# The context on two cores instead of three, the latent grid on six, and loads cut to the rows that a core looks at

## The edit

The context goes to two cores (0 and 4), 64 tokens each instead of 43 (or 42). The latent grid goes to six, with two narrow bands (6 columns) on the cores behind the context cores and four of 13. The tokens that a core computes, counted from the constants and `core_tokens` (layer 0, with its margin, plus layer 1):

| core | 0 | 1 | 2 | 3 | 4 | 5 | 6 | 7 |
|---|---|---|---|---|---|---|---|---|
| before | 128+43 | 108+48 | 128+43 | 108+48 | 128+42 | 108+48 | 108+56 | 109+56 |
| after | 128+64 | 84+24 | 104+52 | 112+52 | 128+64 | 84+24 | 112+52 | 105+52 |

`row_order` is unchanged, so it packs cores 1 and 5 now. Beside this, x, layer 0's attention bias (latent cores) and the cached keys and values (latent cores) are loaded by indirect DMAs on GpSimd with a table of row numbers (`rows`, filled by `row_numbers`), into tiles set to zero before; rows that a core does not look at are skipped. Context cores skip the bias and the cache entirely.

```diff
-CTX_AT = (0, 2, 4)
-COLUMNS = {6: (0, 14), 1: (14, 12), 3: (26, 12), 5: (38, 12), 7: (50, 14)}
+CTX_AT = (0, 4)
+COLUMNS = {2: (0, 13), 3: (13, 13), 1: (26, 6), 5: (32, 6), 6: (38, 13), 7: (51, 13)}
...
+        def picked(tile, table, column, sem):
+            pool.indirect_dma_start(tile, None, table, bass.IndirectOffsetOnAxis(ap=rows[0:tile.shape[0], column:column + 1], axis=0),
+                                    bounds_check=table.shape[0] - 1, oob_is_err=False).then_inc(sem, 16)
+        G.memset(xs[:], 0.0).then_inc(xs_clr.sem, 1)
+        pool.wait_ge(rows_ld.sem, 16)
+        pool.wait_ge(xs_clr.sem, 1)
+        for b in range(NBK[0]):
+            picked(xs[:, b], x_n, ROWS_X + b, x_ld.sem)
         G.memset(gring[:], 0.0).then_inc(ring_clr.sem, 1)
...
-            pool.dma_start(ckT[:].rearrange("p c m -> p (c m)"), ck_t[l]).then_inc(mix_ld.sem, 16)
-            pool.dma_start(cv[:], cv_n[l]).then_inc(mix_ld.sem, 16)
             pool.dma_start(pool_blk[:], pool_t[l]).then_inc(mix_ld.sem, 16)
-            pool.dma_start(bias[0:NCT[l], :, 0:NKEY[l]], bias_n[l, 0:NCT[l], :, 0:NKEY[l]]).then_inc(bias_ld.sem, 16)
...
+            G.memset(ckT[:], 0.0).then_inc(mix_clr.sem, 1)
+            G.memset(cv[:], 0.0).then_inc(mix_clr.sem, 1)
+            pool.wait_ge(mix_clr.sem, mix_clr.at(l, 2))
+            picked(ckT[:].rearrange("p c m -> p (c m)"), ck_t.rearrange("l p n -> (l p) n"), ROWS_CACHE + l, mix_ld.sem)
+            picked(cv[:], cv_n.rearrange("l p n -> (l p) n"), ROWS_CACHE + l, mix_ld.sem)
...
+            if l == 0:
+                G.memset(bias[:, :, 0:P], 0.0).then_inc(mix_clr.sem, 2)
...
+                for h in range(NH):
+                    picked(bias[:, h, 0:NKEY[0]], bias_n, ROWS_BIAS + h, bias_ld.sem)
+            else:
+                pool.dma_start(bias[0:NCT[1], :, 0:NKEY[1]], bias1_n).then_inc(bias_ld.sem, 16)
...
+        act.dma_start(rows[:], rows_n).then_inc(rows_ld.sem, 16)
         act.dma_start(vec[:], vecs).then_inc(vec_ld.sem, 16)
-        act.dma_start(xs[:], x_n).then_inc(x_ld.sem, 16)
...
+def row_numbers(core):
+    plan = core_tokens(core)
+    context = core in CTX_AT
+    out = np.full((P, NROWS), SKIPPED, np.uint32)
...
+        wanted = (token >= 0) & looked_at[np.maximum(token, 0)]
+        out[wanted, ROWS_X + b] = (b * P + p)[wanted]
+    if not context:
+        wanted = np.array(plan["need0"])
+        for h in range(NH):
+            out[wanted, ROWS_BIAS + h] = (h * P + p)[wanted]
+        for l in range(DEPTH):
+            out[:, ROWS_CACHE + l] = l * P + p
...
```

More of the change, by code:

```diff
@@ L72 @@
 V_B, V_G1, V_G2, V_PS, V_CONV, NVEC = 0, 48, 56, 64, 66, 72
+ROWS_X, ROWS_BIAS, ROWS_CACHE, ROWS_STORE = 0, NBK[0], NBK[0] + NH, NBK[0] + NH + DEPTH
+NROWS = ROWS_STORE + 5 * DEPTH
+SKIPPED = 1 << 20
 CONSTS = {}
@@ L78 @@
                   ("sel1", NSEG[1]), ("own1", NCT[1]), ("rows0", NCT[0]), ("back0", NCT[0]), ("rows1", NCT[1]), ("mask0", NSEG[0]), ("mask1", NSEG[1]), ("rcnt0", 2 * NCT[0]), ("rcnt1", 2 * NCT[1]),
-                  ("iota", TOPK), ("eps", 1), ("cached", 1), ("skip0", 1), ("skip1", 1), ("store", 5 * DEPTH)):
+                  ("iota", TOPK), ("eps", 1), ("cached", 1), ("skip0", 1), ("skip1", 1)):
     CONSTS[_name] = (NCONST, _n)
@@ L155, in then, with build @@
         self.eng.wait_ge(self.sem, self.n)
-def build(nc, x_n, c_row, fg_row, vecs, ada_t, in_t, out_t, q_t, sk_t, uv, bias_n, pool_t, ck_t, cv_n, consts,
+def build(nc, x_n, rows_n, c_row, fg_row, vecs, ada_t, in_t, out_t, q_t, sk_t, uv, bias_n, bias1_n, pool_t, ck_t, cv_n, consts,
           y_n, k_t, v_n):
@@ L179, in build @@
     stat = at("stat", [P, 32])
-    store = at("store", [P, 5 * DEPTH], U32)
+    rows = at("rows", [P, NROWS], U32)
     xs = at("xs", [P, NBK[0], D])
@@ L254, in build @@
     kvi_rdy = S("kvi_rdy")
+    rows_ld, xs_clr, mix_clr = S("rows_ld"), S("xs_clr"), S("mix_clr", 4)
     x_ld, c_ld, vec_ld, cst_ld, fg_ld = S("x_ld"), S("c_ld"), S("vec_ld"), S("cst_ld"), S("fg_ld")
-    mix_ld, bias_ld, cached_rdy, sk_ld = S("mix_ld", 48), S("bias_ld", 16), S("cached_rdy", 1), S("sk_ld", 16)
+    mix_ld, bias_ld, cached_rdy, sk_ld = S("mix_ld", 48), S("bias_ld", 16 * NH), S("cached_rdy", 1), S("sk_ld", 16)
     w_ld = [S(f"w_ld{i}") for i in range(WR)]
@@ L379, in _ @@
         G = nc.gpsimd
+        chain = Chain(pool, pool_ch)
+        def picked(tile, table, column, sem):
[6 more added lines that the diff above has]
+            picked(xs[:, b], x_n, ROWS_X + b, x_ld.sem)
         G.memset(gring[:], 0.0).then_inc(ring_clr.sem, 1)
-        chain = Chain(pool, pool_ch)
         for l in range(DEPTH):
@@ L387, in _ @@
                 pool.wait_ge(ada_used.sem, 2 * len(ADA_NORM1) - 4)
-            pool.dma_start(ckT[:].rearrange("p c m -> p (c m)"), ck_t[l]).then_inc(mix_ld.sem, 16)
-            pool.dma_start(cv[:], cv_n[l]).then_inc(mix_ld.sem, 16)
             pool.dma_start(pool_blk[:], pool_t[l]).then_inc(mix_ld.sem, 16)
-            pool.dma_start(bias[0:NCT[l], :, 0:NKEY[l]], bias_n[l, 0:NCT[l], :, 0:NKEY[l]]).then_inc(bias_ld.sem, 16)
-            if l:
-                pool.wait_ge(sc_mm.sem, sc_mm.at(0, GROUPS[0]))
-                pool.dma_start(sk[:].rearrange("p h k -> p (h k)"), sk_t[l]).then_inc(sk_ld.sem, 16)
             if l == 0:
@@ L399, in _ @@
                 pool.wait_ge(vec_ld.sem, 16)
-            G.tensor_scalar(bias[0:NCT[l], :, NKEY[l]:KEYS[l]], ident[0:NCT[l]].unsqueeze(1).to_broadcast([NCT[l], NH, PAST]),
-                            0.0, const("cached")[0:NCT[l]], ALU.mult, ALU.add).then_inc(cached_rdy.sem, 1)
+            G.memset(ckT[:], 0.0).then_inc(mix_clr.sem, 1)
[3 more added lines that the diff above has]
+            picked(cv[:], cv_n.rearrange("l p n -> (l p) n"), ROWS_CACHE + l, mix_ld.sem)
+            masked = bias[0:NCT[l], :, P:KEYS[l]]
+            last = G.tensor_scalar(masked, ident[0:NCT[l], 0:1].unsqueeze(1).to_broadcast([NCT[l], NH, KEYS[l] - P]),
+                                   0.0, const("cached")[0:NCT[l]], ALU.mult, ALU.add)
+            last.then_inc(cached_rdy.sem, 1)
+            if l == 0:
+                G.memset(bias[:, :, 0:P], 0.0).then_inc(mix_clr.sem, 2)
+                pool.wait_ge(mix_clr.sem, mix_clr.at(l, 4))
+                pool.wait_ge(cached_rdy.sem, cached_rdy.at(l, 1))
+                for h in range(NH):
+                    picked(bias[:, h, 0:NKEY[0]], bias_n, ROWS_BIAS + h, bias_ld.sem)
+            else:
+                pool.dma_start(bias[0:NCT[1], :, 0:NKEY[1]], bias1_n).then_inc(bias_ld.sem, 16)
+                pool.wait_ge(sc_mm.sem, sc_mm.at(0, GROUPS[0]))
+                pool.dma_start(sk[:].rearrange("p h k -> p (h k)"), sk_t[l]).then_inc(sk_ld.sem, 16)
             c, w = SEG_C[l], SEG_W[l]
@@ L448, in _ @@
             last.then_inc(conv_rdy.sem, 1)
-            if l == 0:
-                chain.then(G.tensor_copy(store[:], const("store")))
             for c in range(4):
                 pool.indirect_dma_start(k_t.rearrange("l c p m -> (l c p) m"),
-                                        bass.IndirectOffsetOnAxis(ap=store[:, 5 * l + c:5 * l + c + 1], axis=0),
+                                        bass.IndirectOffsetOnAxis(ap=rows[:, ROWS_STORE + 5 * l + c:ROWS_STORE + 5 * l + c + 1], axis=0),
                                         kT[:, c, 0:TCTX], None, bounds_check=DEPTH * 4 * P - 1, oob_is_err=False) \
@@ L459, in _ @@
             pool.indirect_dma_start(v_n.rearrange("l m c -> (l m) c"),
-                                    bass.IndirectOffsetOnAxis(ap=store[:, 5 * l + 4:5 * l + 5], axis=0),
+                                    bass.IndirectOffsetOnAxis(ap=rows[:, ROWS_STORE + 5 * l + 4:ROWS_STORE + 5 * l + 5], axis=0),
                                     vN[:, 0], None, bounds_check=DEPTH * P - 1, oob_is_err=False).then_inc(kv_st.sem, 16)
@@ L1031, in _ @@
             if l == 0:
-                dve.wait_ge(x_ld.sem, 16)
+                dve.wait_ge(x_ld.sem, 32)
             for b in range(NBK[l]):
@@ L1067, in _ @@
                     if n == 0:
-                        dve.wait_ge(bias_ld.sem, bias_ld.at(l, 16))
+                        dve.wait_ge(bias_ld.sem, bias_ld.at(l, 16 if l else 16 * NH))
                         dve.wait_ge(cached_rdy.sem, cached_rdy.at(l, 1))
@@ L1295, in core_constants @@
         put(f"skip{l}", np.where(needed, l * EXPERTS, 2 * DEPTH * EXPERTS)[:, None])
-    for l in range(DEPTH):
-        first = [P * (4 * l + c) for c in range(4)] + [P * l] if core == CTX_AT[0] else [8 * DEPTH * P] * 5
-        out[:, CONSTS["store"][0] + 5 * l:CONSTS["store"][0] + 5 * l + 5] = np.arange(P)[:, None] + np.array(first)
     put("eps", np.full((P, 1), EPS))
@@ L1301, in core_constants @@
     put("iota", np.tile(np.arange(TOPK), (P, 1)))
+    return out
+def row_numbers(core):
+    plan = core_tokens(core)
+    context = core in CTX_AT
+    out = np.full((P, NROWS), SKIPPED, np.uint32)
+    p = np.arange(P)
+    looked_at = np.zeros(plan["length"] + 1, bool)
```

(27 more changed lines are left out.)

## The program it belongs to

```python
def _layer(x, mods, params, attend):
    sh1, sc1, gt1, sh2, sc2, gt2 = mods              # silu(c) @ w_ada + b_ada
    h = _rmsnorm(x, g1) * (1 + sc1) + sh1
    a_in, a_b, a_c, p_in, q, k, v = split(h @ w_in_l)
    y_attn, ctx_kv = attend(q, k, v)   # latent: a window of 16 columns, all 4 rows, and 128 cached keys
    y = concatenate([_short_conv(a_in, a_b, a_c), _multi_pool(p_in), y_attn])
    x = x + gt1 * (y @ w_out_l)
    h = _rmsnorm(x, g2) * (1 + sc2) + sh2
    x = x + gt2 * _peer(h, wq_l, sk_l, u_l, v_l)
    return x, ctx_kv

def _peer(x, w_q, sub_keys, u, v):
    ...            # 8 heads, the best 16 of 128 x 128 experts each: 128 experts a token
    h = gelu(einsum('tkd,td->tk', u[experts], x))
    return einsum('tk,tkd->td', gates * h, v[experts])
```

## Where the time went without the edit

| | us | MB moved | mean GB/s |
|---|---|---|---|
| median of 3 runs | 846.26 (844.21 to 846.72) | | |
| the profiled execution, its own time | 850.25 | | |
| its span, slowest core (7) | 848.4 | 277.05 | 327 |
| span of core 0 (context) | 846.8 | 284.38 | 336 |
| span of core 1 (latent) | 838.5 | 267.61 | 319 |

### Profiler output for the unedited kernel

The page is one execution under the profiler, slowest core; times in us unless marked ns, Lnnn a source line. Parts: engine busy times, 40 slices in busy tenths (PEclk is TensorE's granted clock), DMA queues, the critical chain, the costliest instruction groups (busy, mean ns, idle before and its releaser), DMA issues.

```text
span 848.4 us, 7629 instructions; the slowest of 8 cores (838.5 to 848.4 us)
## 1 busy us (share of the span) xinstructions
PE 625.4 (74%) x2268; PEld 317.6 (37%) x2268; DVE 500.3 (59%) x1189; ACT 281.2 (33%) x800; POOL 296.2 (35%) x272
## 2 busy tenths in 40 slices
PE   1499988769788787877767777778878656666774
PEld 0468877544243333322222222367755201011110
DVE  3723692827575676767666544442844566657745
ACT  1210231324343343534343433411322343424333
POOL 4100093143334343444434352200751443334430
PEclk9988999798999999999999999987978775556576
DMA  8999999999999999999999999999999999999994
GB/s 269 334 342 344 339 320 338 326 319 341 344 339 323 336 335 335 332 340 337 333 332 332 332 324 331 308 334 344 291 341 332 295 344 339 340 327 341 346 325 178
DMA packets 43035, 277.05 MB, mean 327 GB/s; under 512 B 8689, under 2 KB 8817, under 8 KB 9714
## 3 DMA queue, kind: packets, MB, share of 16 engines
q0 software_dynamic: 29152, 177.77, 61.8%
q1 hardware_dynamic: 13408, 96.74, 34.1%
q10 hardware_dynamic: 434, 2.06, 0.8%
HBM read 304.57 MB, written 1.31 MB: 361 GB/s over the span
## 4 chain that ended last, share of the span: by engine, by line
DMA 50%; PE 27%; DVE 9%; issue 5%; ACT 5%; POOL 2%; another core or an unknown queue 1%; SPq 1%; POOLq 0%; DVEq 0%; PEldq 0%; ACTq 0%
DMA gring_mix<-in_uv_dram,idx 24%; DMA gring<-in_uv_dram,idx 20%; PE ps L550 8%; PE ps L721 8%; DMA wring<-in_ada_t_dram 4%; PE ps L679 3%; PE ps L648 2%; DVE wring L931 2%; DMA wring<-in_in_t_dram 2%; PE ps L579 2%; DVE gring L1162 2%; DVE gring_mix L1162 1%; ACT diag L896 1%; ACT wgt L892 1%
## 5 line engine op out<-in xcount | busy, mean ns | idle before, releaser
L721 PE MATMUL ps<-gring,diag 128*128 128x512 f32 (+1 forms) x480 | 234.3, 752 | 88.5 <-ACT diag L896 88.4
L1162 DVE CUSTOM_DVE_ANT_0 gring<-gring,h 128x1024 f32<-128x1024 f32 x120 | 147.4, 1229 | 136.8 <-DMA gring<-in_uv_dram,idx 136.7
L479 POOL DMA_INDIRECT gring<-in_uv_dram,idx x120 | 136.4, 1137 | 215.0 <-PE ps L721 168.7
L721 PE MATMUL ps<-gring_mix,diag 128*128 128x512 f32 (+1 forms) x288 | 132.7, 721 | 50.7 <-ACT diag L896 49.9
L721 PEld LDWEIGHTS ps<-gring,diag 128*128 128x128 f32 (+1 forms) x480 | 68.3, 194 | 250.6 <-ACT diag L896 200.3
L931 DVE CUSTOM_DVE_ANT_0 wring<-wring,c_b 128x1024 f32<-128x1024 f32 x96 | 116.2, 1238 | 53.6 <-DMA wring<-in_ada_t_dram 53.1
L890 ACT ACTIVATE act_h<-hid 128x1 f32<-128x1 f32 x192 | 38.9, 203 | 305.5 <-DVE hid L1162 305.3
L1162 DVE CUSTOM_DVE_ANT_0 gring_mix<-gring_mix,h 128x1024 f32<-128x1024 f32 x72 | 88.3, 1226 | 63.7 <-DMA gring_mix<-in_uv_dram,idx 63.5
L479 POOL DMA_INDIRECT gring_mix<-in_uv_dram,idx x72 | 82.8, 1150 | 109.7 <-PE ps L721 101.4
L721 PEld LDWEIGHTS ps<-gring_mix,diag 128*128 128x128 f32 (+1 forms) x288 | 39.7, 187 | 138.3 <-ACT diag L896 110.3
L550 PE MATMUL ps<-hT,wring 128*128 128x128 f32 (+4 forms) x512 | 79.1, 313 | 4.4 <-DMA wring<-in_in_t_dram 1.9
(11 more groups left out here) (151 smaller groups left out, 560.2 us busy)
## 6 DMA issues: line engine op xcount, KB each, us to landing
wring<-in_ada_t_dram SPq DMA_DIRECT2D x48, 1024.0 KB, 14.1
wring<-in_in_t_dram SPq DMA_DIRECT2D x20, 1024.0 KB, 23.3
wring<-in_q_t_dram SPq DMA_DIRECT2D x16, 1024.0 KB, 11.4
wring<-in_out_t_dram SPq DMA_DIRECT2D x8, 1024.0 KB, 12.3
sk<-in_sk_t_dram POOLq DMA_DIRECT2D x2, 1024.0 KB, 15.8
gring<-in_uv_dram,idx POOLq DMA_INDIRECT x120, 16.4
gring_mix<-in_uv_dram,idx POOLq DMA_INDIRECT x72, 16.5
xs<-in_x_n_dram ACTq DMA_DIRECT2D x1, 1024.0 KB, 16.6
```

Source lines behind the costliest of these rows:

```text
L479: pool.indirect_dma_start(slot(R)[0:NROW[l]], None, uv, bass.IndirectOffsetOnAxis(ap=idx[0:NROW[l], r:r + 1], axis=0), bounds_check=DEPTH ...
L721: last = mm(sums(l, half), diag[0:n_row, R % DIAGS, 0:n_own], slot(R)[0:n_row, D + half * 512:D + (half + 1) * 512], start=r == 0, stop=r ...
L1162: V.tensor_tensor_reduce(slot(R)[0:n_row, 0:D], slot(R)[0:n_row, 0:D], h2[0:n_row], 1.0, 0.0, ALU.mult, ALU.add, hid[0:n_row, r:r + 1]).th ...
```

## On the chip

Change in run time: -0.95%.

| | before | after |
|---|---|---|
| median of 5 runs, us | 846.26 (844.21 to 847.01) | 838.09 (835.30 to 840.39) |
| ratio to the kernel before, 95% interval | | 0.9905 [0.9887, 0.9924] |
| profiled execution, its own time, us | 850.25 | 840.39 |
| span of the slowest core, us | 848.4 (core 7) | 838.6 (core 3) |
| MB moved, cores 0 + 1 | 284.38 + 267.61 = 552.0 | 303.78 + 216.50 = 520.3 |

What follows compares the result with a forecast made beforehand. The prediction took DMA gathers of expert rows as the bound, neighbouring cores sharing about 672 GB/s. Core 0 summed to 831 us, the other pairs' heavier cores to about 836 in span; forecast 836 us, 8 in 10 between 820 and 860.

Steps and rivals of the forecast that it cites:

- The two cores of a pair share one limit near 672 GB/s: While a context core and its neighbour gather, their summed rate stays almost constant, limited near 672 GB/s.
- The third window that the prediction read: Layer 1 before the change: cores at 336 + 316 GB/s, the neighbour using 0.77 of its engine time.
- A core's own limit near 400 GB/s: Any one core's DMA tops out near 400 GB/s, from 316 GB/s at 0.77 engine time, about 410 at full use.
- The neighbour's idle engines leave its bandwidth to the context core: Neighbour gathering 84 rows instead of 108 takes about 290 GB/s in layer 0, leaving core 0 about 383, then 400.
- The sum for core 0, 831 us: Core 0's whole time: 172 us to the gathers, 365, about 104, 180 and a tail of 10, giving 831 us.
- The start: Core 0 up to its first gathers: 172 us, the loads left out being worth some 7.
- Layer 0 from the first gather on: Core 0's layer-0 gathers: 140 MB at 383 GB/s in 365 us.
- The weights between the layers: Core 0's weight loads between layer 0 and layer 1: about 104 us.
- Layer 1 with the tail: Core 0's last 72 MB at 400 GB/s in 180 us, then a tail of 10 us.
- The loads left out: Skipped loads at the start: 2.5 MB less on a context core, worth some 7 us; 0.5 MB on the others' heavier core.
- The heavier core of the other pairs: Keeps 164 tokens, as core 6 had at 842.5 us; about 836 us in span, setting the end nearly level with context cores.
- The way to the other side: Context core has its own limit near 350 GB/s, so 304 MB take about 890 us; slower was given 0.22.

## Afterwards

### Why the prediction was right, and which terms were off

The prediction was 836 us, between 820 and 860, faster with 0.70; the kernel took 838.09 us, 0.9905 [0.9887, 0.9924] of before. **The main cause is the new placement of the tokens, which cuts the traffic of each pair of neighbouring cores, 552 to 520 MB for cores 0 and 1 and 553 to 544 for cores 6 and 7, and leaves the pair's bandwidth to its busier core.** With the placement alone, the loads as they were, the kernel took 838.38 us, 0.9913 [0.9889, 0.9936] of before. With the loads alone it took 845.54 us, 0.9994 [0.9978, 1.0011].

Point by point:

- *The two cores of a pair share one limit near 672 GB/s.* Held. Before, cores 0 and 1 moved 342 + 329 GB/s in the middle of layer 0; after, 397 + 277. (The third window that the prediction read, in layer 1, fits less well: 336 + 316, where the neighbour took less and core 0 did not take more.) With four cores made to gather no expert rows, core 3, whose neighbour was one of them, moved 420 GB/s instead of 340 and ended at 761.8 us instead of 838.6, its own work unchanged (one execution). The Trainium skill, HBM Reference, Specifications, says that the two cores of a domain share its bandwidth, that a core streaming alone measures about 425 GB/s, and that with both streaming each gets about 358. This case agrees on the sharing and on the core alone (421); two cores together stayed below the page's figure, at about 337 each.
- *A core's own limit near 400 GB/s.* A little low: core 0 moved 421 GB/s at full share in layer 1, with its neighbour at 159 and also with its neighbour silent.
- *The neighbour's idle engines leave its bandwidth to the context core; it should take 290 GB/s, and core 0 383.* Held: 277 to 284 in the windows between 180 and 480 us, and 373 to 397. The packing of the neighbour's needed rows onto few DMA engines carries this. With those rows spread over all engines, bytes unchanged, core 0 fell to 349 GB/s and the kernel took 899.64 us, 1.0585 [1.053, 1.0639] of before.
- *The sum for core 0, 831 us.* Measured 831.9 in the profiled execution, but so close a sum is luck: its terms miss in opposite directions. The start took 170 us, not 172. Layer 0 from the first gather on took 374, not 365: in its last 30 us core 0 moved 330 to 348 GB/s, when core 1 had gone on to its weights. The weights between the layers took 107, not 104. Layer 1 with the tail took 180, not 190, since the limit is 421 and not 400.
- *The loads left out (rows of x, bias and cache that a core does not look at) are worth some 7 us at the start of core 0, and 0.5 MB on the latent cores.* This is the step that failed. The bytes were right (2.6 MB less on core 0, 0.45 on core 7), the worth in time was not. With the loads alone the kernel gained nothing that can be measured, and core 0 ended at 841.8 us on average, 842.3 before. Core 0's gathers did begin at 175.7 us before and at 170.2 after, as if the loads had done it; but with the placement alone, the loads as they were, they began at 169.5. The new loads also start x later: its load waits for the table of row numbers, and VectorE waits 10.6 us for it. It cost the sum little, as its start term of 172 us held only 4 of the 7.
- *The heavier core of the other pairs gains only what its partner leaves, and sets the end with the context cores, about 836 us in span.* Held: core 6 ended at 830.6 to 836.1 us and core 3 at 828.8 to 838.6, beside 831.3 to 834.5 for core 0. These pairs lost only 1.5 to 1.7% of their bytes, cores 0 and 1 5.7%.
- *The way to the other side, a limit of the context core near 350 GB/s of its own.* Excluded: 397 and 421 GB/s.

What stays open: with its neighbour silent core 0 still ended at 835.6 us. It began the gathers of layer 1 9 us ahead of the kernel after and lost 13 us from there to the end. About 7 of them are its last gather, which took 21.5 us instead of 14.9, most of that with one DMA engine of sixteen still moving rows. Why one engine falls behind the others, and where the rest went, is not shown.

### What to carry to other kernels

Where DMA bounds a kernel on several cores, add up the rates of neighbouring cores in the same window: if the sum stays where the parts move, balance the work of the pair and not of the core, up to what one core reaches alone. A core with more bytes than any before may then end earlier. Which DMA engines hold the rows is part of that balance: a neighbour whose rows lie on few engines takes less of the shared bandwidth. And try a load left out by itself before counting its bytes as time: here 2.6 MB less on a core moved its end by nothing that could be measured.

### What the runs showed of the hardware

- A neighbour's plain stream of weights takes more from a gathering core (327 to 339 GB/s) than its own packed gathers do (277). A neighbour that gets ahead therefore gives back little: core 0's layer 0 ended only 6 us earlier beside a core that gathered nothing.
- A DMA share near 1.00 says nothing of the rate: at a share of 0.99 to 1.02 the same engines moved 340 GB/s beside a busy neighbour and 420 beside a silent one.
- Packing or spreading the rows of a lighter neighbour, with not one byte more, made 62 us of difference to core 0 in the profiled executions (831.9 to 893.7 us; over five of each, 831.3 to 834.5 and 865.5 to 902.3). Of the 62, 41 come in layer 0, where the two cores share the limit. The other 21 come in layer 1, for most of which the neighbour had ended (719.8 us).
- A gather lands with its slowest DMA engine. With the neighbour's rows spread, one gather of core 0 took 32.4 us, and for some 10 us near the end a single engine of sixteen moved packets (share 0.06, 27 GB/s); with the neighbour silent the same happened for some 13 us before the last gather landed.
